# From the experts to block 2: residual copied beforehand, preparations moved

## The edit

- ScalarE copies the residual, scaled per token and put into row order, into slot 1 as soon as the last quad's gate products are done; VectorE adds it with a plain addition in place of the strided multiply-add.
- Slab 1 of block 2 is therefore loaded only after both residual sums (`h_ffn`), and issued after slabs 0 and 2 to 5.
- The square-root table is loaded right behind the last SiLU, and ScalarE, VectorE and TensorE read the overflow flag into their registers ahead of the loop over the quads.
- The high half of unit 0 moves behind the first pair of squares, those of units 1 and 2 behind the second pair; the low half of unit 0 stands between the two normalisings.
- The constant products between the blocks go from 6 + 8 ahead of the transposes to 2 ahead and 4 between the two token tiles.

```diff
-            scalar=("meta_std", "router_high", "mix_std", "group_exp", "pair_exp", "lambda_exp"),
+            scalar=("meta_std", "router_high", "mix_std", "group_exp", "pair_exp", "lambda_exp", "residual_kept"),
...
+        residual = lambda t: slot(1)[:, t * D:(t + 1) * D]
...
-            for m in range(RING2):
-                sp.wait_ge(ev("expert_slab_used"), RING * (QUADS - 1) + m + ASIDE + 1)
+            for m in (0, 2, 3, 4, 5, 1, 6, 7):
+                if m == 1:
+                    sp.wait_ge(ev("h_ffn"), TT)
+                else:
+                    sp.wait_ge(ev("expert_slab_used"), RING * (QUADS - 1) + m + ASIDE + 1)
                 second_slab(m)
...
+            act.wait_ge(*mark("overflow_known"))
+            more = act.value_load(overflow[0:1, 0:1], min_val=0, max_val=1)
             for q in range(1, QUADS):
...
+                if q == QUADS - 1:
+                    act.wait_ge(ev("expert_slab_used"), q * RING + QUAD)
+                    for t in range(TT):
+                        ins = s.activation(in_order(residual(t)), by_row(h_tok[:, t, :]), ACT.Copy, scale=st(4, t))
+                    ins.then_inc(ev("scalar_mark"), 1)
                 silu_of(q)
+                if q == QUADS - 1:
+                    square_root_ahead(1)
...
-            act.wait_ge(*mark("overflow_known"))
-            more = act.value_load(overflow[0:1, 0:1], min_val=0, max_val=1)
             with act.If(more > 0):
...
-
-            high2(0)
-            square_root_ahead(1)
+                square_root_ahead(1)
+
             for t in range(TT):
                 act.wait_ge(ev("ffn_summed"), t + 1)
                 s.activation(junk2, ps[:, 4 + 2 * t:6 + 2 * t, :], ACT.Square, accum_out=st(6, t))\
                     .then_inc(ev("tok_square"), 1)
                 act.wait_ge(ev("tok_square"), 2 * TT + t + 1)
                 s.activation(st(7, t), st(6, t), ACT.Sqrt, scale=1.0 / D, bias=EPS).then_inc(ev("tok_std"), 1)
-            high2(1)
+            high2(0)
             for t in range(TT):
                 act.wait_ge(ev("h_ffn"), t + 1)
                 s.activation(junk, ffn_tmp[:, t, :], ACT.Square, accum_out=st(9, t)).then_inc(ev("tok_square"), 1)
                 act.wait_ge(ev("tok_square"), 3 * TT + t + 1)
                 s.activation(st(10, t), st(9, t), ACT.Sqrt, scale=1.0 / D, bias=EPS).then_inc(ev("tok_std"), 1)
-                if t == 0:
-                    high2(2)
+            high2(1)
+            high2(2)
             for c in range(DC):
                 turned(1, c)
                 s.activation(hi2[:, c, :], of_chunk(c), ACT.Copy, scale=g2("norm_mix_g_2", c))\
...
-            low2(0)
             dve.wait_ge(ev("gain_ffn_loaded"), 16)
+            dve.wait_ge(*mark("residual_kept"))
             for t in range(TT):
...
-                v.scalar_tensor_tensor(out=in_order(ffn_tmp[:, t, :]), in0=by_row(h_tok[:, t, :]), scalar=st(4, t),
-                                       in1=in_order(ffn_tmp[:, t, :]), op0=ALU.mult, op1=ALU.add)\
-                    .then_inc(ev("h_ffn"), 1)
+                v.tensor_tensor(ffn_tmp[:, t, :], ffn_tmp[:, t, :], residual(t), ALU.add).then_inc(ev("h_ffn"), 1)
             for t in range(TT):
                 dve.wait_ge(ev("tok_std"), 3 * TT + t + 1)
                 chain(v.reciprocal(st(11, t), st(10, t)))
                 v.tensor_scalar(h2n[:, t, :], ffn_tmp[:, t, :], st(11, t), None, ALU.mult).then_inc(ev("tok_normed"), 1)
+                if t == 0:
+                    low2(0)
             low2(1)
...
-                    if no == 0 and t == 1:
-                        keep_busy(18, 1)
+                    if t == 1:
+                        keep_busy(*((4, 0) if no else (18, 1)))
...
+            more = pe.value_load(overflow[0:1, 0:1], min_val=0, max_val=1)
             for q in range(1, QUADS):
...
-            more = pe.value_load(overflow[0:1, 0:1], min_val=0, max_val=1)
             with pe.If(more > 0):
...
-            keep_busy(6, 0)
-            pe.wait_ge(ev("h_ffn"), 1)
-            keep_busy(8, 0)
+            keep_busy(2, 0)
             turn_rows(h2n, 1)
```

More of the change, by code:

```diff
@@ L1606, in softplus_of_lambda @@
                 chain(v.tensor_scalar(sc(4), sc(4), -LRU_C, None, ALU.mult))
+            dve.wait_ge(*mark("overflow_known"))
+            more = dve.value_load(overflow[0:1, 0:1], min_val=0, max_val=1)
             for q in range(1, QUADS):
@@ L1625, in _ @@
                     softplus_of_lambda()
-            dve.wait_ge(*mark("overflow_known"))
-            more = dve.value_load(overflow[0:1, 0:1], min_val=0, max_val=1)
             with dve.If(more > 0):
```

## The program it belongs to

```python
def rms_norm(x, g):
    xf = x.astype(jnp.float32)
    y = xf * lax.rsqrt(jnp.mean(xf * xf, axis=-1, keepdims=True) + EPS)
    return (y * g.astype(jnp.float32)).astype(x.dtype)
...
def hier_moe(h, w_group_router, ...):
    ...
    a = jnp.einsum('nd,edf->nef', t, w_gate)
    b = jnp.einsum('nd,edf->nef', t, w_up)
    hid = jax.nn.silu(a) * b * combine[:, :, None]
    routed = jnp.einsum('nef,efd->nd', hid, w_down)
    shared = (jax.nn.silu(t @ w_sh_gate) * (t @ w_sh_up)) @ w_sh_down
    return (routed + shared).reshape(bsz, slen, d)

def first_block(...):
    ...
        h = h + rms_norm(mix, post_mix_norm[l])
        ffn = hier_moe(rms_norm(h, pre_ffn_norm[l]), ...)
        h = h + rms_norm(ffn, post_ffn_norm[l])
    return h[:, N_META:]

def second_block(x, ...):
        h = rmsnorm(x, norm_mix_g[l])
        proj = h @ w_in[l]
        u_x, u_g, q, k, v, g_lru, g_att = jnp.split(proj, split_idx, axis=-1)
        ...
```

## Baseline

| | |
|---|---|
| median of 3 runs | 879.93 us (879.6 to 880.28) |
| the profiled execution's own time | 876.48 us |
| its span | 874.7 us |
| mean granted TensorE clock | 0.967 |
| busy: TensorE, VectorE, ScalarE, GpSimd | 794.3, 498.5, 376.6, 47.8 us |
| moved over DMA | 205.79 MB, mean 235 GB/s |

### One profiled run, no edit

One profiled execution on the slowest core, in us unless ns is written; L12 is line 12 of the kernel. 1 busy time (PEld: TensorE's weight loads), 2 busy tenths in 40 slices (PEclk: granted clock), 3 DMA queues, 4 the chain that ended last, 5 costly groups with the idle time before them and its releaser, 6 DMA issues.

```text
span 874.7 us, 13047 instructions
## 1 busy us (share of the span) xinstructions
PE 794.3 (91%) x5299; PEld 622.3 (71%) x5299; DVE 498.5 (57%) x823; ACT 376.6 (43%) x626; POOL 47.8 (5%) x114
## 2 busy tenths in 40 slices
PE   6998999999668757879999999999999999999995
PEld 5987788664334423459988776678878999999974
DVE  6787667211011020087948887676676666666675
ACT  5574767211001100064556556574354444444454
POOL 5000120101001101000000000000000000000000
PEclk9999999999889878999999999999999999999998
DMA  9970195899999999996328544246545565555001
GB/s 277 375 251 20 50 349 211 336 420 421 421 421 421 420 421 420 400 317 215 122 105 291 188 150 144 98 175 233 174 165 193 193 193 188 180 183 181 40 0 49
DMA packets 77997, 205.79 MB, mean 235 GB/s; under 512 B 5720, under 2 KB 48896, under 8 KB 65648
## 3 DMA queue, kind: packets, MB, share of 16 engines
q1 hardware_dynamic: 69454, 150.44, 48.3%
q0 software_dynamic: 8480, 54.49, 15.4%
q10 hardware_dynamic: 2, 0.00, 0.0%
HBM read 203.87 MB, written 1.05 MB: 234 GB/s over the span
## 4 chain that ended last, share of the span: by engine, by line
PE 67%; DMA 15%; DVE 9%; ACT 6%; issue 3%; SPq 0%; POOL 0%; ACTq 0%; DVEq 0%
DMA big<-in_w_up 11%; PE ps L2078 11%; PE ps L2080 10%; PE ps L2079 10%; PE ps L1900 6%; PE ps L1901 5%; PE ps L1902 5%; PE ps L2229 5%; PE ps L2417 3%; DMA big<-in_w_down 3%; PE ps L2205 2%; PE ps L2243 2%; PE ps L2418 2%; ACT WH L688 1%; ACT WH L679 1%
## 5 line engine op out<-in xcount | busy, mean ns | idle before, releaser
L1184 DVE TENSOR_TENSOR WL<-big,WH 128x1024 fp32r<-128x1024 f32 x154 | 186.7, 1222 | 66.1 <-ACT WH L688 65.3
L688 ACT ACTIVATE WH<-big 128x1024 fp32r<-128x1024 f32 x154 | 160.3, 1052 | 88.9 <-PE ps L2080 63.8
L1900 PE MATMUL ps<-XX,WH 128*128 128x256 f32 (+1 forms) x448 | 130.3, 291 | 0.1
L1902 PE MATMUL ps<-XX,WL 128*128 128x256 f32 (+1 forms) x448 | 128.3, 286 | 0.0
L1901 PE MATMUL ps<-XX,WH 128*128 128x256 f32 (+1 forms) x448 | 128.2, 286 | 0.0
L2229 PE MATMUL ps<-big 128*32 128x256 f32 x1024 | 75.1, 458 | 38.5 <-DMA big<-in_w_gate 27.3
L2078 PE MATMUL ps<-WH,XX 128*128 128x512 f32 x240 | 99.0, 413 | 1.7 <-DVE big L1693 1.4
L2079 PE MATMUL ps<-WH,XX 128*128 128x512 f32 x240 | 93.7, 391 | 0.0
L2080 PE MATMUL ps<-WL,XX 128*128 128x512 f32 x240 | 93.7, 391 | 0.0
L2229 PEld LDWEIGHTS ps<-big 128*32 128x32 f32 x1024 | 41.0, 131 | 73.5 <-issue 61.4
L1900 PEld LDWEIGHTS ps<-XX,WH 128*128 128x128 f32 x448 | 86.3, 193 | 2.0 <-issue 0.9
(11 more groups left out here) (404 smaller groups left out, 1221.0 us busy)
## 6 DMA issues: line engine op xcount, KB each, us to landing
big<-in_w_in SPq DMA_DIRECT2D x35, 1024.0 KB, 9.2
big<-in_w_gate SPq DMA_DIRECT2D x16, 1024.0 KB, 16.6
big<-in_w_up SPq DMA_DIRECT2D x16, 1024.0 KB, 17.2
big<-in_w_down SPq DMA_DIRECT2D x16, 1024.0 KB, 18.5
big<-in_w_gate POOLq DMA_DIRECT2D x16, 1024.0 KB, 18.2
big<-in_w_up POOLq DMA_DIRECT2D x16, 1024.0 KB, 19.1
big<-in_w_down POOLq DMA_DIRECT2D x16, 1024.0 KB, 19.8
big<-in_w_mlp_up SPq DMA_DIRECT2D x16, 1024.0 KB, 5.3
```

Source lines behind the costliest of these rows:

```text
L688: s.activation(dst, src, ACT.Copy).then_inc(ev("unit_high"), 1)
L1184: v.tensor_tensor(dst, src, h.bitcast(F32), ALU.subtract).then_inc(ev("unit_split"), 1)
L1900: mm(o, h, rh, start=first, stop=False, skip_group_check=skip)
L1902: return mm(o, l, rh, start=False, stop=last, skip_group_check=skip)
```

## Measured

Run time stayed within half a per cent, up by 0.28%.

The changed kernel took 881.85 us (median of 20 runs, 877.78 to 883.26), the kernel before 879.84 us beside it (875.64 to 881.24). The ratio is 1.0028, 95% interval [1.0018, 1.0038], which on 880 us is 2.5 us slower; the two medians lie 2.0 us apart.

The account below looks back on a forecast made before the run. It took one chain from expert sums to block 2's first product as the bound, TensorE waiting: 0.9 (slab) + 1.6 (clock) = 2.5 us slower, less 0.4, so 879.9 + 2.1 = 882.0 us, range 879.0 to 883.8.

Parts of the forecast that it names:

- The shorter chain: Expert sums to block 2's first product: earlier square and plain additions bring the second token half's sum near 381.0, not 383.4.
- An earlier first square: After combining's first half, near 374.2: the square no longer waits until 374.98 behind a weight copy and table load; returns 0.8 us.
- two plain additions: Residual on VectorE: about 1.22 us per token half instead of 2.06 us strided; two return 1.6 us.
- The transfer: Slot 1's slab, issued only after the second sum near 381.1, lands about 386.4; median 5.4 us, never under 4.9.
- The first product: Start of block 2: after the slab, high half (1.0), high copy (0.38), low copy (0.40): 388.4 instead of 387.46, 0.9 us lost.
- The clock: TensorE nearly idle from 376 to 388, then several microseconds of real products at half rate; a loss of about 1.6 us.
- Less competition for the last down-projection weights: The held-back slab no longer competes with the last down-projection weights' loading; perhaps 0.4 us less loss.
- What the constants cost by themselves: Constant products before block 2: counted only through the clock, fourteen having lifted it before 387.46; no separate size given.

## Afterwards

### Why the prediction was right

The prediction forecast 882.0 us, slower; measured was 881.85, a ratio of 1.0028 [1.0018, 1.0038], and in a second series 881.51, a ratio of 1.0010 [0.9998, 1.0023].

The main cause of the loss is the slab of weights that the change holds back. The copied residual was put into the slot of block 2's second slab, so that slab is fetched only after the second residual sum. It then takes 5.7 us to land (6.0 in a second trace), all of it on the chain to the first product, and TensorE's pause behind it is followed by products at the low clock. Two pairs of runs show it:

- With the changed kernel's few constant products (products that nobody reads and that only keep TensorE busy, here two and four): when the residual was kept elsewhere and the slab loaded at its old time, the first product came 1.7 to 2.0 us sooner and the low stretch on the products vanished. The kernel took 880.66 us, ratio 1.0001 [0.9990, 1.0012], which its timed runs do not separate from the repeat of the changed kernel.
- With the old fourteen constant products, all ahead of the transposes, in both: 882.45 us, ratio 1.0036 [1.0022, 1.0049], with the slab held back, and 878.98 us, ratio 0.9982 [0.9970, 0.9993], with it free. These intervals are clear of each other; the slab costs 4.8 us there, and 5.2 by the traces.

Point by point:

- **The shorter chain, forecast 2.4 us.** An earlier first square (0.8) and two plain additions (1.6). The square came 0.65 us earlier and the additions saved 1.6, so the second residual sum came 2.2 us sooner, 9.7 us after the last copy of the down products instead of 11.9. Right.
- **The transfer, forecast to be issued at once and to land about 5.4 us later.** It was issued at 384.8 and ScalarE's copy from it began at 390.56, after a wait of 3.43 us; from issue to landing it took 5.7 us, and 6.0 in the second trace. The path was right, the length 0.3 to 0.6 us short. By the Trainium skill, page "DMA: Bandwidth & Descriptors", section "Anatomy of one DMA — SWDGE (gpsimd) path", a transfer costs about 2.0 us and its bytes at 436 GB/s, which gives an estimate of 4.4 us for 1 MB on another issuing path. No run here has that path; in this trace other loads were in flight beside the slab, the core moved 276 GB/s in the mean from 384.8 to 390.5 us, and the trace's 5.7 us decides.
- **The first product, forecast 0.9 us later.** It came 1.6 and 1.9 us later in two traces. This term was too small by 0.7 to 1.0: the gain was 0.2 smaller, the transfer 0.3 to 0.6 longer, and small gaps in the copies made the rest. (The steps that the forecast named, 386.4 + 1.0 + 0.38 + 0.40, add up to 388.2 and not to its 388.4; the 0.2 had no step of its own.)
- **The clock, forecast to cost 1.6 us.** From the first product to the end the changed kernel took 1.7 and 1.8 us more. The size was right, the picture only in part. The forecast had TensorE nearly idle up to block 2 for want of constant products, and real products at half rate from there. There was indeed a low stretch from 383.8 to 390.6 us, but it met the transposes, and behind the slab it did not set the first product. The level was back at 1.00 when, after a pause of 1.7 us, block 2 began; 1.4 us into its products (1.1 in the second trace) it fell to 0.50 and stayed there for 3.4 us. The pause is the slab's doing: with the slab free it was 0.3 us and no fall followed. With the old fourteen constants put back and the slab still held, the kernel was no better: 882.45 us, TensorE still for 4.3 us and block 2 at half rate for about 5.2 us. With eight constants in the pause instead, the low stretch on the products vanished, and the rest of the kernel took 487.6 us instead of 489.0: 1.4 us of the 1.7 to 1.8 are the clock's.
- **Less competition for the last down-projection weights, forecast 0.4 us.** Not shown. The down products started 0.9 and 1.1 us after their inputs in two traces of the kernel before, and 0.1 to 1.1 us in four traces with the slab held back; with the slab free 1.4 and 2.1. Traces of single executions scatter more than the term.
- **What the constants cost by themselves.** The forecast had them only through the clock. Four of them between the transposes of the two token tiles held back ready rows by 1.5 us once the slab was out of the way. With the slab free and the old constants instead, the first product came 1.0 us sooner still, 14.9 us after the last copy instead of 16.0 in the kernel before, and the kernel took 878.98 us, ratio 0.9982 [0.9970, 0.9993]. What is left of the change is thus a gain of 1.6 us by the timed runs (0.6 to 2.6) and about 0.8 by the traces, which the held-back slab and the new place of the constants took back.

The traces add up to 3.3 to 3.8 us for the change, the timed runs to 2.5 and, repeated, 0.9 us. The remainder was not found. The forecast's terms add up to 2.1 us, with the first product taken 0.7 to 1.0 us too early and 0.4 us taken off for something that no run shows. That the total met the forecast so closely is therefore partly luck; the direction and the two mechanisms, slab and clock, were right.

### What to carry to other kernels

A scratch buffer borrowed from a weight ring puts the flight of the transfer that it holds back on the chain: here 5.7 us of flight, a first product 1.7 to 3.1 us later than with the slab free, and a pause that the clock answered, against 2.2 us gained. Before borrowing, look for the slot whose next writer comes after your last reader anyway; here the place of the normalised rows was free at the same moment. Judge constant products by two things: the clock over the real products that follow, and whether they stand in front of rows that are ready. Here eight of them in TensorE's last pause removed a low stretch, while four between two steps of the chain held it up by 1.5 us.

### What the runs showed of the hardware

- Reading the residual with a stride of 128 elements costs either engine about the same: 2.0 us per 128x1024 on ScalarE (a pair took 4.02 us) and 1.98 to 2.06 on VectorE, against 1.0 and 1.2 us for dense operations of that size. The Trainium skill, page "SBUF — State Buffer", says in the section "Door 1: The DMA port swizzle" that each access that crosses to a new 16-byte line pays a penalty; the numbers fit, but no run here varied the stride.

```profile
357.49 4.02 ACT L971 ACTIVATE big<-hT,stat 128x1024 f32<-128x1024 f32 x2 [11.21 <-PE ps L2239]
```

- TensorE pauses at the branch over the overflow code, though its body is not entered: 3.9 us before the constants with the flag read just ahead of it (two traces), and 3.0 to 3.1 us with the flag read before the loop (six traces). The branch's own record in the kernel before lasts 6.6 us, from 373.2 us until the constants. It did not set the first product in the kernel before or in the changed one; with the slab free and the old constants it did in part, since it delayed the fourteen constants that the transposes waited behind.
- The same pause does not always lower the clock. After 3.0 to 3.1 us of stillness and two constants it fell to 0.50 in all four traces; after the same stillness, with fourteen constants, it stayed at 1.00 in one kernel and fell in another, whose constants were the same. The Trainium skill, page "TensorE: Matmul & The Clock Gate", says in its section "What's actually happening" that the number of slow products is run-variable. The fourteen constants agree, as far as two different kernels can show it; the two traces of the changed kernel hardly differ (3.4 us at the low level in both).
- Ahead of block 2's first product TensorE stood still for at most 0.5 us in five traces, and no fall followed on the products; it stood still for 1.7, 2.0 and 4.3 us in the three others, and the products ran at 0.50 for 3.4, 3.4 and 5.2 us.
